# A hybrid RWKV-7 and convolution layer on eight cores: first two slots reordered, output weights placed and loaded anew, R and gate moved behind the last level

## What was changed

- The first projection weights are laid out by unit, so that a unit's part can be given up as a whole.
- Slots -2 and -1: the low part of block 1 is formed by VectorE in slot -2 (before: GpSimd); the squares of block 1 are taken by ScalarE in slot -1 behind the key modulation (before: at the end of slot -2); slot -1 has one convolution tap a unit and no tick before the key norms; later slots have one tap more.
- Output weights lie in two tensors where the key units' weights were and load in four pieces, each behind a step of slot 29; yc loads in four pieces in slot 28, x_own in four pieces in slots 30 and 31.
- Output products are given out differently over slots 30 and 31; the silu of z moves from fill points 8 to 11 of slot 30 to points 4 to 7.
- VectorE forms R and the gated tile behind the last level (16) of the inversion.

```diff
--- before.py
+++ after.py
@@ -204,8 +204,8 @@
         self.taps = self.fixed[:, KB + 3 * NP:].rearrange("p (b t) -> p b t", b=NP - OWN_TAP_BLOCKS)
         self.xt = placed("xT", [P, KB, RB])
         self.mix = placed("mix", [P, 2, NU, RB])
-        self.whi = placed("w_hi", [P, KB, NU * P], F32R)
-        self.wlo = placed("w_lo", [P, KB, NU * P], F32R)
+        self.whi = placed("w_hi", [P, NU, KB, P], F32R)
+        self.wlo = placed("w_lo", [P, NU, KB, P], F32R)
         self.conv = placed("conv", [P, NP, OWN])
         self.sz = placed("conv_silu_z", [P, NP, OWN])
         self.odd = placed("conv_odd", [P, OWN])
@@ -306,6 +306,9 @@
     def side(h):
         return slice(h * HB, (h + 1) * HB)
 
+    def by_unit(a):
+        return a.rearrange("p (u c) -> p u c", c=P)
+
     def prefix_at(o, places):
         return [kb for kb, at in enumerate(places) if at == o]
 
@@ -378,7 +381,7 @@
         def split_prefix(kb):
             r = kb % len(first.rooms)
             act.wait_ge(p_loaded[r], 16 * (kb // len(first.rooms) + 1))
-            act.activation(first.whi[:, kb], first.rooms[r], ACT.Copy, scale=first.gcol[:, kb:kb + 1]).then_inc(phi_ready, 1)
+            act.activation(first.whi[:, :, kb], by_unit(first.rooms[r]), ACT.Copy, scale=first.gcol[:, kb:kb + 1]).then_inc(phi_ready, 1)
 
         act.wait_ge(setup, 1)
         act.activation(eps[:, 1:2], eps[:, 0:1], ACT.Sqrt)
@@ -468,8 +471,8 @@
         def low_prefix(kb):
             v.wait_ge(phi_ready, kb + 1)
             v.wait_ge(lo_ready, 2 * KB)
-            v.scalar_tensor_tensor(first.wlo[:, kb], first.rooms[kb % len(first.rooms)], first.gcol[:, kb:kb + 1],
-                                   first.whi[:, kb].bitcast(F32), MUL, SUB).then_inc(plo_ready, 1)
+            v.scalar_tensor_tensor(first.wlo[:, :, kb], by_unit(first.rooms[kb % len(first.rooms)]), first.gcol[:, kb:kb + 1],
+                                   first.whi[:, :, kb].bitcast(F32), MUL, SUB).then_inc(plo_ready, 1)
 
         def taps(k):
 
@@ -589,12 +592,18 @@
 OUT_PARTS = 4
 
 
+SILU_HOOK = 4
+YC_AFTER = ("L", "u2", "q8", "q16")
+OW_AFTER = ("L", "q2", "q4", "q16")
+XRES_AFTER = (("q2", 0), ("q8", 0), ("q2", 1), ("q8", 1))
+
+
 def out_due(k):
 
     if k == 0:
-        return (0, 0, 0, 0, 0, 2, 4, 6, 8, 8, 10, 12)
+        return (1, 2, 2, 3, 4, 4, 5, 6, 7, 8, 8, 8)
     if k == 1:
-        return tuple(OUT_STEPS - 4 + n for n in (1, 2, 3, 4, 4, 4, 6, 8, 10, 12, 14, 16))
+        return tuple(OUT_STEPS // 2 + n for n in (2, 4, 6, 8, 8, 8, 10, 12, 14, 16, 18, 20))
     return tuple(2 * OUT_STEPS - 4 + n for n in (1, 2, 3, 4, 4, 4, 4, 4, 4, 4, 4, 4))
 
 
@@ -697,12 +706,13 @@
     O = later("o", [P, 2, NH, HD], "x_lo", 4096)
 
     yg = later("y_gate", [P, 2, NP, TT], "x_hi", 4 * KB * RB)
-    ow = later("ow", [P, KB, D], "w_hi")
-    pg = later("post_g", [P, 2, 512], "w_hi", 4 * KB * D)
-    z = later("z", [P, NP, OWN], "w_lo")
-    sz = later("silu_z", [P, NP, OWN], "w_lo", 8192)
-    xres = later("x_own", [P, OWN_TILES, 2, 512], "w_lo", 16384)
-    ots = [later("out0", [P, 2, 512], "w_lo", 32768), later("out1", [P, 2, 512], "x_lo", 4 * KB * RB + 4096)]
+    keys = (NP + 1) * KB * P * 4
+    ow = [later("ow_gated", [P, NP, D], "w_lo"), later("ow_conv", [P, NP, D], "w_hi")]
+    pg = later("post_g", [P, 2, 512], "w_hi", 4 * NP * D)
+    xres = later("x_own", [P, OWN_TILES, 2, 512], "w_hi", keys)
+    z = later("z", [P, NP, OWN], "w_lo", keys)
+    sz = later("silu_z", [P, NP, OWN], "w_lo", keys + 8192)
+    ots = [later("out0", [P, 2, 512], "w_lo", 4 * NP * D), later("out1", [P, 2, 512], "x_lo", 4 * KB * RB + 4096)]
     T = sb("S_sum", [P, NP, HD])
     S = sb("S", [P, NP, HD])
     banks = ps("banks", [P, RING, 512])
@@ -731,7 +741,7 @@
     z_loaded, tz_ready, sz_ready, y_ready = sem("z_loaded"), sem("tanh_z"), sem("silu_z_ready"), sem("y_ready")
     ow_loaded, yc_loaded = [sem(f"ow_loaded{b}") for b in range(OUT_PARTS)], sem("yc_loaded")
     std_ready, out_std_ready, sq_added = sem("o_std"), sem("out_std"), sem("out_squares_added")
-    pg_loaded, xres_loaded = sem("post_g_loaded"), sem("x_own_loaded")
+    pg_loaded, xres_loaded = sem("post_g_loaded"), [sem(f"x_own_loaded{u}") for u in range(OWN_TILES)]
     acc_filled, out_squared, out_scaled = sem("acc_filled"), sem("out_squared"), sem("out_scaled")
     out_ready, last_ready, stored = [sem(f"out_ready{ct}") for ct in range(2)], sem("last_ready"), [sem(f"out_stored{b}") for b in range(2)]
     setup, vch, ech, pch = sem("setup"), sem("vchain"), sem("echain"), sem("pchain")
@@ -828,21 +838,25 @@
 
         sp.wait_ge(pj_filled, (blocks - 1) * NU)
         sp.wait_ge(yc_stored, 16)
-        sp.dma_start(yc[:], yc_dram.rearrange("(b p) t -> p b t", p=P)).then_inc(yc_loaded, 16)
-
-        def out_weights(n):
-            kbs = OUT_ORDER[n * KB // OUT_PARTS:(n + 1) * KB // OUT_PARTS]
-            rows = inp["w_out"][0, kbs[0] * P:(kbs[-1] + 1) * P, :]
-            sp.dma_start(ow[:, kbs[0]:kbs[-1] + 1], rows.rearrange("(k p) d -> p k d", p=P)).then_inc(ow_loaded[n], 16)
+        for p, step in enumerate(YC_AFTER):
+            ring.wait_filled(sp, (step, first_own))
+            sp.dma_start(yc[:, p], yc_dram[p * P:(p + 1) * P, :]).then_inc(yc_loaded, 16)
+
+        sp.wait_ge(pj_filled, (blocks - 1) * NU + NP + 1)
+        for n, step in enumerate(OW_AFTER):
+            kb = OUT_ORDER[n * KB // OUT_PARTS]
+            ring.wait_filled(sp, (step, first_own + 1))
+            rows = inp["w_out"][0, kb * P:(kb + KB // OUT_PARTS) * P, :]
+            sp.dma_start(ow[kb // NP][:, kb % NP:kb % NP + KB // OUT_PARTS], rows.rearrange("(k p) d -> p k d", p=P)).then_inc(ow_loaded[n], 16)
 
         sp.wait_ge(pj_filled, blocks * NU)
-        for n in range(OUT_PARTS):
-            out_weights(n)
-            if n == 1:
-                sp.dma_start(z[:], mix_dram[NP:].rearrange("u p t -> p u t")).then_inc(z_loaded, 16)
-        with nc.allow_non_contiguous_dma("broadcast over partitions"):
-            sp.dma_start(pg[:].rearrange("p c d -> p (c d)"), inp["post_g"][0:1, :].to_broadcast([P, D])).then_inc(pg_loaded, 16)
-        sp.dma_start(xres[:].rearrange("p u c d -> p u (c d)"), inp["x_own"][HALO:].rearrange("(u p) d -> p u d", p=P)).then_inc(xres_loaded, 16)
+        sp.dma_start(z[:], mix_dram[NP:].rearrange("u p t -> p u t")).then_inc(z_loaded, 16)
+        for u, (step, after) in enumerate(XRES_AFTER):
+            ring.wait_filled(sp, (step, first_own + 2 + after))
+            if u == 1:
+                with nc.allow_non_contiguous_dma("broadcast over partitions"):
+                    sp.dma_start(pg[:].rearrange("p c d -> p (c d)"), inp["post_g"][0:1, :].to_broadcast([P, D])).then_inc(pg_loaded, 16)
+            sp.dma_start(xres[:, u].rearrange("p c d -> p (c d)"), inp["x_own"][HALO + u * TT:HALO + (u + 1) * TT]).then_inc(xres_loaded[u], 16)
         for u in range(OWN_TILES):
             for ct in range(2):
                 if u == OWN_TILES - 1 and ct == 1:
@@ -948,8 +962,8 @@
             def hook(point):
                 for m, unit in units_due(s, point):
                     keep_unit(m, unit)
-                if s == out_slot and point >= FILLS - OWN_TILES:
-                    silu_tanh(point - (FILLS - OWN_TILES))
+                if s == out_slot and SILU_HOOK <= point < SILU_HOOK + OWN_TILES:
+                    silu_tanh(point - SILU_HOOK)
 
             if has_e:
                 ring.wait_filled(act, ("lora_w", s))
@@ -982,6 +996,8 @@
                 for p in range(NP):
                     last = act.activation(km[:, p], tha[:, p], ACT.Identity, scale=vec[:, 3, p:p + 1], bias=omk[:, p:p + 1])
                 last.then_inc(t1_ready, 1)
+            if s == -1:
+                squares(1)
             if has_i:
 
                 act.wait_ge(A_ready, i + 1)
@@ -1095,7 +1111,7 @@
                 if c > first_own:
                     act.wait_ge(sq_summed, c - first_own)
                 act.activation(osq[:], O[:, c % 2], ACT.Square).then_inc(osq_ready, 1)
-            if s % 2 == 0 and s > first_slot and 0 <= m < blocks:
+            if s % 2 == 0 and 2 <= m < blocks:
                 squares(m)
 
         act.wait_ge(c_loaded, 16 * n_consts)
@@ -1133,7 +1149,7 @@
             pool.tensor_tensor(out[:, 0:1], carry[:, 1 - m % 2, o:o + 1], keep[:, b, 0:1], ADD).then_inc(mixed, 1)
 
         def add_x(u):
-            pool.wait_ge(xres_loaded, 16)
+            pool.wait_ge(xres_loaded[u], 16)
             for ct in range(1 if u == OWN_TILES - 1 else 2):
                 pool.wait_ge(out_scaled, 2 * u + ct + 1)
                 o = ots[u % 2][:, ct]
@@ -1155,8 +1171,8 @@
             def hook(point):
                 for m, unit in units_due(s, point):
                     mix_unit(m, unit)
-                if s == out_slot and point >= FILLS - OWN_TILES:
-                    n = point - (FILLS - OWN_TILES)
+                if s == out_slot and SILU_HOOK <= point < SILU_HOOK + OWN_TILES:
```

(33 more changed lines are left out.)

## The program it belongs to

```python
h = rmsnorm(x, pre_g)
p = h @ w_in
ps = token_shift(p[..., :N_SHIFT], mu_shift)
r, k, v, z_r = (ps[..., i * D_RWKV:(i + 1) * D_RWKV] for i in range(4))
w_log = -softplus(-(w0 + tanh(wd) @ w_up)) - 0.5
decay = exp(-exp(w_log)); a = sigmoid(a0 + ad @ a_up)
kk = l2_normalised_per_head(k * k_k)
k = k * (1.0 + (a - 1.0) * k_a)
o = wkv7_scan(r, decay, k, v, kk, a)          # state 64 x 64 per head
o = group_norm_heads(o, gn_g, gn_b) + sum(r * k * r_k) * v
y_rwkv = o * silu(z_r)
c = layer_norm(causal_depthwise_conv(u * sigmoid(gt), dw_w, dw_b), ln_g, ln_b)
y_conv = silu(c) * silu(z_c)
out = concatenate([y_rwkv, y_conv]) @ w_out
x = x + rmsnorm(out, post_g)
```

## Where the time went without the edit

| | |
|---|---|
| median of 3 runs | 1328.55 us (1320.91 to 1331.66) |
| profiled execution, its own time | 1324.3 us |
| span of its slowest core (core 1) | 1322.5 us; the cores span 1305.4 to 1322.5 |
| PE busy | 1210.3 us, 92% |
| DVE busy | 881.8 us, 67% |
| ACT busy | 719.2 us, 54% |
| POOL busy | 601.3 us, 45% |
| chain that ended last | PE 65%, DVE 16%, ACT 8%, issue 6% |

### Profiler output for the unedited kernel

How to read it: one execution, slowest core, us unless ns; L and a number is a source line. 1 busy time by engine, 2 the same in 40 slices (tenths; PEclk the granted TensorE clock), 3 DMA queues, 4 the chain that set the end, 5 groups by cost and what they waited for, 6 DMA issues and landing times.

```text
span 1322.5 us, 68619 instructions; the slowest of 8 cores (1305.4 to 1322.5 us)
## 1 busy us (share of the span) xinstructions
PE 1210.3 (92%) x30884; PEld 1072.1 (81%) x30884; DVE 881.8 (67%) x1982; ACT 719.2 (54%) x1685; POOL 601.3 (45%) x880
## 2 busy tenths in 40 slices
PE   4999959999999999999999998989999998987897
PEld 3988958898888888888888888888888888986563
DVE  4899766777676767676667665676766666654552
ACT  4334246666656666656566655667656564543431
POOL 2444276364536463636354645454545353442121
PEclk9999979999999999999999999999999998998899
DMA  6424310111111110101010101010102021015000
GB/s 190 164 102 139 119 64 13 58 36 36 36 36 36 36 41 31 68 4 68 4 68 4 68 4 67 4 67 4 67 4 99 4 67 35 4 41 203 3 33 33
DMA packets 18611, 71.36 MB, mean 54 GB/s; under 512 B 1936, under 2 KB 2064, under 8 KB 16272
## 3 DMA queue, kind: packets, MB, share of 16 engines
q1 hardware_dynamic: 18320, 66.97, 14.8%
HBM read 61.72 MB, written 5.24 MB: 51 GB/s over the span
## 4 chain that ended last, share of the span: by engine, by line
PE 65%; DVE 16%; ACT 8%; issue 6%; POOL 2%; DMA 1%; DVEq 0%; SPq 0%; ACTq 0%; POOLq 0%
PE b_acc L1682 25%; PE b_banks L1805 6%; PE b_banks L1789 5%; PE b_banks L1820 5%; PE b_banks L545 4%; DVE b_X_V L1546 4%; PE b_banks L1867 2%; DVE b_conv L486 2%; PE b_acc L1732 2%; PE b_banks L1891 2%; PE b_acc L1720 2%; ACT b_xT L865 2%; PE b_banks L1905 2%; PE b_banks L1833 1%; PE b_banks L2007 1%
## 5 line engine op out<-in xcount | busy, mean ns | idle before, releaser
L1682 PE MATMUL b_acc<-b_x_hi,b_w_hi 128*128 128x256 f32 x1152 | 338.1, 294 | 0.7 <-issue 0.7
L1682 PE MATMUL b_acc<-b_x_hi,b_w_lo 128*128 128x256 f32 x1152 | 337.6, 294 | 0.0
L1682 PE MATMUL b_acc<-b_x_lo,b_w_hi 128*128 128x256 f32 x1152 | 336.1, 294 | 0.0
L900 ACT ACTIVATE b_keep<-b_raw,b_mu 128x256 f32<-128x256 f32 x144 | 73.2, 508 | 290.7 <-DVE b_raw L1356 289.5
L1682 PEld LDWEIGHTS b_acc<-b_x_hi,b_w_hi 128*128 128x128 f32 x1152 | 221.0, 192 | 6.4 <-issue 1.0
L1682 PEld LDWEIGHTS b_acc<-b_x_hi,b_w_lo 128*128 128x128 f32 x1152 | 220.5, 191 | 4.9 <-issue 0.5
L1682 PEld LDWEIGHTS b_acc<-b_x_lo,b_w_hi 128*128 128x128 f32 x1152 | 219.9, 192 | 4.9 <-issue 0.3
L1131 POOL COPY b_carry<-b_raw 128x1 f32<-128x1 f32 x144 | 37.1, 257 | 283.9 <-ACT b_raw L901 283.4
L1202 POOL TENSOR_TENSOR b_k_mod<-b_k_mod,b_mix 128x512 f32<-128x512 f32 x32 | 40.8, 1276 | 181.5 <-DVE b_log_W L1523 178.0
L1356 DVE TENSOR_TENSOR b_raw<-b_acc,b_rs 128x256 f32<-128x256 f32 x144 | 60.2, 418 | 84.5 <-PE b_acc L1682 80.1
L1805 PEld LDWEIGHTS b_banks<-b_U,b_L_T 32*32 32x32 f32 x8192 | 82.1, 106 | 33.1 <-issue 10.0
(11 more groups left out here) (223 smaller groups left out, 2908.5 us busy)
## 6 DMA issues: line engine op xcount, KB each, us to landing
b_xT<-in_xT_seen SPq DMA_DIRECT2D x16, 1024.0 KB, 4.9
b_xT<-in_x_seen SPq DMA_DIRECT2D x15, 1024.0 KB, 5.3
a_w<-in_w_units SPq DMA_DIRECT2D x20, 512.0 KB, 4.9
b_mix<-in_w_prefix SPq DMA_DIRECT2D x8, 576.0 KB, 5.3
b_ow<-in_w_out SPq DMA_DIRECT2D x4, 1024.0 KB, 12.4
a_xT<-in_xT_own SPq DMA_DIRECT2D x4, 544.0 KB, 8.3
own_mix<-a_mix SPq DMA_DIRECT2D x8, 256.0 KB, 2.2
b_x_own<-in_x_own SPq DMA_DIRECT2D x1, 2048.0 KB, 19.4
```

Source lines behind the costliest of these rows:

```text
L900: act.activation(keep[:, g % 2], raw[:, g % 2], ACT.Copy, scale=mq[:, o:o + 1])
L1682: last = pe.matmul(pj[g % 2], w[:, kb, cs], x[:, m % 2, kb], start=kb == 0 and n == first_term, stop=kb == KB - 1 and n == last_term)
```

## On the chip

The kernel now needs 1.3% less time.

The change makes the kernel faster: 1310.49 us (1305.21 to 1311.97, 4 runs) against 1324.73 us (1318.97 to 1331.66, 4 runs) for the kernel before beside it, a ratio of 0.9868 with a 95% interval of 0.9837 to 0.9899, some 17 us by the ratio (13 to 22). The two medians lie 14.2 us apart. The profiled execution took 1305.2 us; its cores span 1292.7 to 1303.4 us, where they spanned 1305.4 to 1322.5.

A forecast was written before the change was run, and what follows sets the result against it. The prediction took TensorE as the bound through most of the span, with only its idle stretches to be won: 1328.6 - 14 (start of the state phase) - 4 (end), about 1310 us, range 1299 to 1321.

The forecast's parts named there:

- The two waits at the start of the state phase: Start of state phase: TensorE's waits of 11.2 and 5.0 us should shrink to about 2 and 3, giving 11.
- 3 more from the clock: Behind those waits, 185 to 208 us: a shorter pause gives back some 3 us of TensorE's low-clock stretch.
- The extra tap: One more convolution tap per later slot: it sits where VectorE has room; no cost was counted.
- The end of the kernel: Slot 30 on: earlier output products, four moved to slot 31, gated-tile wait gone, less costs: 4 us net.
- R and gate behind the last level: Slot 30's 3.2 us wait for the gated tile goes; slot 31's gated products lose about 2 us.
- The early weights: Weights' early arrival at the kernel's end: by itself worth nothing beyond the 4 us net counted there.
- The way to the other side: VectorE paces the first two slots; gate and silu stall slots 30-32 by 2-4 us each; near 1335 us; chance slower 0.04.

The follow-up runs named there:

- the new tail alone: The changed kernel with slots -2 and -1 and the taps as before, against the kernel before: 1320.41 us, ratio 0.9968.

## Afterwards

### Why the prediction was right, and where its terms were off

The forecast was 1310 us with a range of 1299 to 1321; it is 1310.49. The main cause is shown: TensorE idled where the state phase starts because the programs of other engines stood in the wrong order, and reordering them cut that stretch from 50.9 to 37.7 us. That this change alone, without the new tail, takes 10.3 us off the mean over cores and runs, and the new tail alone 6.6, where both together take 16.2 (1313.8 to 1297.6 us), says how the gain divides. But that the forecast is met to a fraction of a us is luck. It was taken from 1328.6 us, and the kernel before, run again beside the changed one, took 1324.7, so the medians differ by 14.2 us where 18 were forecast (17 by the ratio). And three terms have errors that cancel: a start of about the size forecast, a cost in the following slots that was forecast as none, and an end twice as large as forecast.

Below, times of a stretch are means of the eight cores of one profiled execution, if nothing else is said.

**The two waits at the start of the state phase.** The forecast read two waits of TensorE in slot -1, 11.2 us ahead of the key norms and 5.0 us for the second block's row scales. It laid the first to program order: GpSimd formed the low part of the second block of inputs, its load came only then, and ScalarE squared it before anything of slot -1 could go on. With the low part on VectorE and the squares later, the waits should become 2 and 3 us, with 3 more from the clock, 14 in all. They went from 11.1 and 4.8 us to 2.0 and 0.9, and the stretch from the first projection product of the state phase to slot 0 from 50.9 to 37.7 us: 13.2. TensorE's idle time in it fell by 11.1 us; the rest, about 2 us, goes with the clock: half clock went from 18.8 us, 10.6 of them busy, to 5.5, all busy. Four kernels with the same start took 37.7 to 39.9 us. Both moves are needed: with the low part back on GpSimd this stretch took 43.8 us, with the squares back at the end of slot -2 42.6. The fewer taps in slot -1 and the step left out ahead of the key norms came with them and were not tried apart. What the forecast missed here is a wait of 2.3 us for raw units: VectorE's low part (2.29 us) stands ahead of them, and with that part back on GpSimd the wait is 0.2 us.

The clock belongs to this. Five-microsecond windows of the kernel before, on its slowest core:

```profile
170.00:175.00 5.00, 3.55 (x35) 3.05 (x33) 2.43 (x3) 0.49 (x2) 5.00 (x6) 1.00 0.00 0
175.00:180.00 5.00, 0.00 (x0) 0.00 (x0) 2.67 (x4) 0.91 (x2) 4.66 (x11) 0.70 0.65 210
180.00:185.00 5.00, 0.00 (x0) 0.00 (x0) 0.81 (x3) 4.76 (x14) 1.11 (x2) 0.50 0.27 82
185.00:190.00 5.00, 4.95 (x34) 4.94 (x35) 2.87 (x8) 4.85 (x14) 2.31 (x2) 0.50 0.32 133
190.00:195.00 5.00, 4.93 (x39) 4.72 (x38) 4.79 (x12) 1.03 (x3) 3.03 (x5) 0.94 0.00 0
```

TensorE stops, the granted clock (the last value but two) falls to 0.50, which is 1.2 of 2.4 GHz, and the first 5 us of work afterwards run at that rate. The Trainium skill, TensorE: Matmul & The Clock Gate, in its part on the HAM clock gate, puts it this way: "the default state is throttled, and activity releases the throttle". These windows agree: the clock falls in the idle stretch, and in 190 to 195 us, with work back, its mean is 0.94.

**The extra tap, put down as free.** The forecast said that one more convolution tap at a slot's end costs nothing, as VectorE has room there. It does not have it in every slot. Slots 1 to 11 without half-clock stretches took 348.3 us before and 351.6 after; with one tap less per slot (and eight taps of the last channel block left out) 349.0. TensorE's waits for VectorE's first steps of a slot were 3.7 us over these slots before, 7.5 after, and 3.9 with the tap gone again. This is the step that failed in kind. VectorE is busy 68% of the span, but an instruction of about 0.66 us at the end of its slot puts off its first steps in the next one, for which TensorE waits. Slot 0 grew from 27.8 to 29.1 us too, which the tap does not explain. In the means, slots 0 to 27 took back 5.2 us. Of that, 2.1 are in slots 12 to 25; counted without half-clock stretches these slots grew by 0.6 only (446.8 to 447.4), which points to the clock and to chance for most of it.

**The end of the kernel, put at 4 us net, gave 8.4.** The forecast counted slots 30 to the end, where output products now fill from slot 30's first point and four of twelve move to slot 31. These slots gave 3.3 us (138.0 to 134.7), close to the 4. The other 5.1 us came in slots 28 and 29, which the forecast left out. Slot 30 alone went from 50.0 to 39.0 us, with 18.8 us of half clock becoming 7.3 and 10.5 us of idle 6.3. But slots 31 to the end grew from 88.0 to 95.7: they hold four more products (0.43 us each at full clock), the wait for the gated tile, and 14.6 us of half clock where they had 6.7. Against the kernel before, the clock lost in the end was mostly moved, and idle time (21.0 to 17.9 us) makes up nearly the whole 3.3.

Where the products stand matters most here. With nothing but the products given out as before, slot 30 took 49.9 us again (20.5 of half clock) and slots 28 to the end 213.2 us instead of 206.4. So 6.8 of the 8.4 us hang on it: about four are idle time (24.4 to 20.4), the rest goes with half clock (31.1 to 22.3). The forecast had no term of its own for the clock here.

**R and gate behind the last level.** The forecast said that slot 30's wait of 3.2 us for the gated tile goes and one of about 2 comes in slot 31; 2.2 came. The first went because the gated products left slot 30, not because the tile is formed elsewhere: with the late gate and the products as before, TensorE waited 3.6 us in slot 30 and 2.2 in slot 31. So the late gate does not suit the old distribution. In slots 28 and 29 the kernel gained 3.2 and 1.9 us. In slot 28 all of TensorE's half clock went, 3.4 us, and its idle time fell from 2.4 to 0.7 us. With the products as before these two slots still took 34.7 and 37.9 us, so most of their gain is not the distribution's. Whether R's new place or that of the weights did it was not tried.

**The early weights**, forecast as worth nothing by themselves, did not shorten slot 30 where the products stayed late (49.9 us), though the 349 GB/s burst in it had gone. That kernel had the late gate too, so their worth alone is not shown.

**The way to the other side**, that VectorE would pace the first two slots and late gates stall slots 30 to 32, was real in kind and small in size: 2.3 us of waiting for raw units ahead of slot 0, 2.2 for the gated tile in slot 31.

In total: 13.2 at the start, minus 5.2 in slots 0 to 27, 8.4 from slot 28 on, which makes 16.4 for the mean core by these rounded rows (16.2 by the spans), against 18 forecast. What stays open is why slot 0 grew, what shortened slots 28 and 29, and how the cost of the early squares splits among the engines.

### What to carry to other kernels

When an engine idles at a hand-over between phases, read the programs of the other engines in order, not their load: here a 6.7 us block on GpSimd and a load wait on ScalarE, neither busy for long, held TensorE for 16 us, and two moves (with a few taps put off beside them) gave 11 to 13; each of the two undone alone cost 3 to 6. Fill work that has no deadline is worth more than the idle time it fills, where TensorE would fall to half clock: giving out eight output products from the slot's first point, and four later ones in the next slot, brought 6.8 us where the idle time that went was about four. Look at the slots behind as well, as part of the half clock can turn up there. And an engine's spare share says nothing about a given point: one 0.66 us instruction per slot at the end of VectorE's program cost about 3 us over eleven slots.

### What was not expected of the hardware

- GpSimd needed eight instructions of 0.72 to 1.25 us, begun from 167.2 to 174.4 us, for a subtraction of 128x2048 that VectorE did in 2.29 us. They add up to 8.2 us, over three times as long. Over the whole run the median of such an instruction is 0.73 us, which would make 5.8 for eight: this stretch is slower than the rest.
- Of slot 30's 50.0 us before, 18.8 were granted half clock in the mean of the cores, though TensorE's idle time in it was 10.5 us; with 6.3 us idle it was 7.3. Of the 18.8 us TensorE was busy in 14.5. A 128x512 product takes 0.43 us at full and 0.85 at half clock, so an estimate of what the clock cost this slot is half of 14.5, about 7 us, beside the 10.5 of idle.
- The slowest core is not a fixed one: in the profiled executions it was core 1, 5, 0, 1, 0, 5, 0 and 5, and in one of them, with the new tail alone, it lay 17 us above the mean of the cores. Over all runs it lies 9 to 12 us above. A gain of 6.6 us in the mean over cores and runs, of that same kernel, showed as 4 (0 to 9) in the ratio of the times.
